# A new hand-written order of the recurrence steps in a fused GLA and RWKV-7 layer

## The chip, the core and the metric

The kernel runs on one core of one Trainium2 chip. The metric is the device time of one launch in microseconds (us), as the median of repeated runs. TensorE runs the matmuls (PE in the profile, PEld for its weight loads), VectorE is DVE, ScalarE is ACT, GpSimd is POOL, SyncE is SP and issues most of the DMAs. Each engine executes its own list of instructions strictly in the order in which the program lists them, and the lists are tied together by semaphores.

## The reference

One layer with two groups of heads side by side, for a prompt of 4096 tokens and for 8 short streams of 16 tokens. The part that this change touches is the RWKV-7 group:

```python
p = einsum('btd,dc->btc', rms_norm(x, norm_pre), w_in)          # projections
xm = p_shift + mu * (prev - p_shift)                            # token shift
w = exp(-0.606531 * sigmoid(w0 + tanh(wd) @ w_up)); a = sigmoid(a0 + ad @ a_up)
# per token, state S (value x key), 8 heads of 64:
S_t = S_{t-1} (diag(w_t) - kk_t^T (a_t*kk_t)) + v_t^T k_t ;  y_t = S_t r_t
# then GroupNorm, bonus term, SiLU gate, output projection, RMSNorm, residual
x = x + rms_norm(concat(o_gla, o_rwkv) @ w_out, norm_post)
```

The inner loop is evaluated in chunks of 64 tokens: within a chunk a triangular system is solved with small matrices, between chunks only the state S is handed on.

## The kernel before

A first phase (`gla_phase`, up to about 1000 us) does the GLA group and is not touched. The second (`rwkv_phase`) runs over blocks of 256 tokens: block 0 is the 8 streams, blocks 1 to 16 the prompt (`LAST` = 16). A block has 4 chunks (block 0 has 2). In the body of block b three things are woven together:

- the chunks of block b, which form a serial chain through the state;
- the projection of block b+2, in *pieces*: `x12`, `x4`, `x6`, `x0`, `x2`, `x8`, `x10` are the groups of output columns, and one piece is 8 fp16 matmuls of 128x128 by 256 columns (L1616). A body has 39 pieces. They depend on nothing in the chunks and so can be put wherever TensorE would wait;
- from block 15 on, where no projection is left, pieces of the output projection (`out`, 4 matmuls of 512 columns), in the places of later pieces. They need `w_out`, which is loaded and split into two fp16 parts in four portions in the body of block 15, in the lists of SP, ACT and DVE at the first four `out` points.

The steps of chunk q on TensorE, with those of the other engines that release them:

- `meet` (L1765, L1749) multiplies the state; DVE `zc` (L2221) adds; `unknowns` (L1779) needs it;
- `unknowns` is copied out by DVE `even` (L2235) and ACT `odd` (L1942); `advance` (L1790, L1803) needs both; DVE `next` (L2243, L2245) makes the new state, which the next `meet` needs, and ACT `keep_y` takes the output;
- ahead of the chain, for chunk q+1: `scores` (L1695), masked by DVE `masked` (L2195); `turn` (L1706, L1709), copied by ACT `turned`; `solve` (L1719, and L1726, which for the first chunk of a block also needs DVE's transpose `TD` of the inverted blocks, L2203); DVE `keep_w`; `join` (L1736), copied by `join_o` and `join_e`.

The inverses of a block are made by a chain of their own: matmuls `xs0`, `xs1` (L1660), DVE `strict` (L2174), four DMAs to DRAM (L1415), one back (L1423), `invert` on POOL, 61 instructions (L1557 to L1561), one DMA out (L1428), four into `TT` (L1436), and DVE's transpose L2203, placed at `keep_w:4`, for the `solve` of the next block's first chunk. SP issues these in its list between gate loads and stores.

Small steps use parts of the TensorE array: `64*64`, `128*64` or `32*32` in the profile; pieces, `centre`, `variance` and the head sums (`kn`, `bs`) use it whole (`128*128`); `lwa` (L1643) uses `64*128`. The order of all steps is written by hand, one string for each engine; `body_jobs` expands it for each block. `x4*3` is three pieces of x4, a leading `-` means the block one earlier, and `out` is a point at which side engines take their steps of the output projection.

Of the kernel before, what the change touches and what calls it, by code (L numbers as in the profile page):

```python
# [256 lines left out]
def gla_phase(nc, t, c):  # L257
# [719 lines left out]


PE_BODY = """
    meet:0 scores:1 x12*3 -xs0 -xs1 unknowns:0 turn:1 x4 out x4*3 solve:1 advance:0 join:1 x4*2 -bs0 -bs2 meet:1  # L980
    out scores:2 centre:0 x6*3 unknowns:1 turn:2 x6*2 out x6 variance:0 lwa0 solve:2 advance:1 join:2 x0*4 out
    meet:2 scores:3 x0*2 lwa2 x2 unknowns:2 turn:3 x2*2 out x2*2 solve:3 advance:2 join:3 x2 kn0 kn2 x8 meet:3
    out scores:4 x8*5 unknowns:3 turn:4 centre:1 x10 out x10*2 solve:4 advance:3 join:4 x10*3 variance:1 out
""".split()
ACT_BODY = """
    -deviation:1 taken:x12 -high:1 odd:0 tanh_w out turned:1 z1:1 keep_y:0 join_e:1 taken:x4 out centred:0
    squares:0 odd:1 turned:2 out taken:x6 deviation:0 z1:2 keep_y:1 join_e:2 tanh:lw0 tanh:la0 out squares:2
    high:0 taken:x0 tanh:lw2 tanh:la2 odd:2 turned:3 out gamma keep_y:2 z1:3 join_e:3 taken:x2 rnorm:0 out
    rnorm:2 taken:x8 odd:3 turned:4 centred:1 out z1:4 keep_y:3 join_e:4 taken:x10 load_h out
""".split()  # L990
DVE_BODY = """
    -mixed:x10 -normed:1 masked:1 zc:0 -gated:1 mixed:x12 even:0 -strict:0 out -strict:1 -low:1 keep_w:1 next:0
    join_o:1 -bonus:0 mixed:x4 out zc:1 -bonus:2 masked:2 even:1 out mixed:x6 keep_w:2 normed:0 next:1 join_o:2
    gated:0 out zc:2 low:0 masked:3 mixed:x0 decay out even:2 keep_w:3 next:2 join_o:3 clamp:0 mixed:x2 clamp:2
    out zc:3 k_factor masked:4 unit:0 unit:2 k_prime even:3 mixed:x8 out beta a keep_w:4 next:3 join_o:4 rkk out
""".split()
POOL_BODY = "-kappa -r -invert".split()
SP_BODY = """
# [1398 lines left out]
```

## Time and profile before

| what | value |
|---|---|
| median of 3 runs | 2613.44 us (2612.7 to 2614.9) |
| profiled execution, its time and its span | 2613.44 us, 2611.7 us |
| TensorE busy over the span | 2480.8 us (95%) |
| DVE, ACT, POOL busy | 1295.8, 1330.2, 623.7 us |
| mean granted TensorE clock | 0.975 |

The busy time of TensorE counts a matmul from its start to its modelled end, so successive matmuls overlap, and what limits TensorE must be read from the distance of their starts. The granted clock is a share of 2.4 GHz; 0.5 is 1.2 GHz.

### The profile page before, as it was taken

The numbers are of one execution on the slowest core, as the hardware profiler recorded it, in microseconds if no ns is written. First come the engines' busy times: TensorE is split into PE (matmuls) and PEld (weight loads), VectorE is DVE, ScalarE is ACT, GpSimd is POOL, SyncE is SP. The second block draws the span as 40 slices with busy tenths as digits, with TensorE's granted clock in tenths as the row PEclk, the third lists the DMA queues.
The fourth block names the chain that finished last, engine by engine and source line by source line (L and its number), as shares of the span: only waits on it lengthen the run. The fifth ranks groups of instructions, "written<-read, shape, count | busy, mean of one in ns | idle before, by whom it ended". The sixth has DMA issues, their size and how long they took to land.

```text
span 2611.7 us, 70434 instructions
## 1 busy us (share of the span) xinstructions
PE 2480.8 (95%) x30628; PEld 1891.0 (72%) x30628; DVE 1295.8 (50%) x2646; ACT 1330.2 (51%) x2368; POOL 623.7 (24%) x1104
## 2 busy tenths in 40 slices
PE   4899999999999995979999999999999997899998
PEld 4677777777777775768888888888888885544443
DVE  4333344433333324456667666776776765442222
ACT  6345566556555544335555555555555553343332
POOL 0000000000000001245555555555555554100000
PEclk9799999999999997989999999999999997999999
DMA  4112222122111112102122212222122214245444
GB/s 188 57 56 76 75 71 66 62 74 89 60 58 53 41 41 76 47 16 72 59 67 67 67 55 67 67 67 59 49 64 56 61 51 146 82 143 159 152 145 137
DMA packets 171027, 202.47 MB, mean 78 GB/s; under 512 B 90080, under 2 KB 125216, under 8 KB 166368
## 3 DMA queue, kind: packets, MB, share of 16 engines
q1 hardware_dynamic: 166352, 180.66, 22.2%
q10 hardware_dynamic: 4368, 17.30, 1.9%
q8 instruction: 243, 3.98, 0.6%
q14 instruction: 64, 0.52, 0.1%
HBM read 117.65 MB, written 80.28 MB: 76 GB/s over the span
## 4 chain that ended last, share of the span: by engine, by line
PE 47%; DVE 4%; POOL 4%; ACT 2%; DMA 2%; issue 1%; SPq 1%; DVEq 0%; POOLq 0%
PE r_d L1616 30%; POOL r_inv L1559 2%; POOL r_inv_tmp L1557 2%; PE r_d L1671 2%; PE r_RZ L1790 2%; PE r_A L1695 1%; PE r_RZ L1765 1%; PE r_A L1719 1%; PE r_d L1643 1%; PE r_d L1660 1%; PE r_RZ L1779 1%; PE r_RY L1803 1%; PE r_d L1817 1%; PE r_RY L1749 1%; PE r_B L1736 1%
## 5 line engine op out<-in xcount | busy, mean ns | idle before, releaser
L1616 PE MATMUL r_d<-r_hT,w_hi 128*128 128x256 f16 (+1 forms) x3536 | 583.4, 272 | 15.2 <-DMA r_hT<-scratch_hT 15.2
L567 PE MATMUL d<-hT,w_hi 128*128 128x256 f16 (+1 forms) x3264 | 525.9, 270 | 1.4 <-DVE hT L840 1.4
L1616 PE MATMUL r_d<-r_hT,w_lo 128*128 128x256 f16 (+1 forms) x1768 | 475.6, 272 | 0.0
L567 PE MATMUL d<-hT,w_lo 128*128 128x256 f16 (+1 forms) x1632 | 436.6, 270 | 0.0
L1616 PEld LDWEIGHTS r_d<-r_hT,w_hi 128*128 128x128 f16 x3536 | 336.7, 99 | 82.4 <-issue 24.3
L567 PEld LDWEIGHTS d<-hT,w_hi 128*128 128x128 f16 x3264 | 315.6, 98 | 51.1 <-issue 12.5
L1557 POOL TENSOR_TENSOR r_inv_tmp<-r_inv 64x30 f32<-64x30 f32 (+14 forms) x480 | 251.6, 524 | 290.5 <-DMA r_inv<-scratch_blocks 254.1
L1616 PE MATMUL r_d<-w_hi,r_ops 128*128 128x512 f16 x1056 | 317.4, 381 | 2.1 <-DVE w_lo L2286 1.7
L1559 POOL TENSOR_TENSOR r_inv<-r_inv,r_inv_tmp 64x30 f32<-64x30 f32 (+14 forms) x480 | 268.9, 560 | 37.6
L1506 POOL MEMSET r_run_s<- 128x128 f16 x1 | 0.2, 205 | 1000.9 <-POOLq L266 1000.9
L1882 ACT ACTIVATE r_praw<-r_d,r_sc 128x256 f32<-128x256 f32 (+1 forms) x221 | 92.5, 467 | 240.9 <-PE r_d L1616 240.8
L1616 PE MATMUL r_d<-w_lo,r_ops 128*128 128x512 f16 x528 | 201.0, 381 | 0.0
L1616 PEld LDWEIGHTS r_d<-w_hi,r_ops 128*128 128x128 f16 x1056 | 103.1, 98 | 129.1 <-issue 7.7
L1616 PEld LDWEIGHTS r_d<-r_hT,w_lo 128*128 128x128 f16 x1768 | 174.3, 99 | 25.6 <-issue 5.2
L567 PEld LDWEIGHTS d<-hT,w_lo 128*128 128x128 f16 x1632 | 160.4, 98 | 17.4
L567 PE MATMUL d<-w_hi,hT 128*128 128x512 f16 x528 | 157.0, 379 | 0.0
L2093 DVE SCALAR_TENSOR_TENSOR r_ops<-r_d,r_sc,r_praw 128x256 f32<-128x256 f32 (+1 forms) x204 | 87.8, 472 | 109.4 <-ACT r_praw L1882 106.9
L2006 ACT ACTIVATE r_xb<-r_d 128x512 f32<-128x512 f32 x66 | 39.5, 598 | 194.1 <-PE r_d L1616 194.1
L2297 DVE TENSOR_TENSOR r_ops<-r_d,w_hi 128x512 f32<-128x512 f32 x66 | 45.6, 691 | 183.0 <-ACT r_xb L2006 182.9
L558 PE MATMUL tr<-diag,x_tok 128*128 128x128 f32 x528 | 74.0, 285 | 36.5 <-DVE diag L832 36.5
L1567 POOL TENSOR_TENSOR r_ops<-r_ops,r_gin 128x1024 f32<-128x1024 f32 (+1 forms) x17 | 38.9, 2290 | 264.5 <-DVE r_scr L2149 264.5
L567 PE MATMUL d<-w_lo,hT 128*128 128x512 f16 x264 | 100.1, 379 | 0.0
(270 smaller groups left out, 4737.6 us busy)
## 6 DMA issues: line engine op xcount, KB each, us to landing
x_tok<-in_x SPq DMA_DIRECT2D x33, 512.0 KB, 4.3
r_ops<-in_x SPq DMA_DIRECT2D x33, 512.0 KB, 4.2
out_y<-r_ops SPq DMA_DIRECT2D x33, 512.0 KB, 2.9
scratch_hT<-hT SPq DMA_DIRECT2D x16, 1024.0 KB, 6.8
r_hT<-scratch_hT ACTq DMA_DIRECT2D x16, 1024.0 KB, 4.8
scratch_mg<-m_hl SPq DMA_DIRECT2D x33, 256.0 KB, 2.0
r_zr<-scratch_zr SPq DMA_DIRECT2D x33, 256.0 KB, 3.3
r_bon<-scratch_bonus SPq DMA_DIRECT2D x33, 256.0 KB, 3.9
```

The lines of the kernel that those rows point to most:

```text
L558: mm = pe.matmul(tr_bank[half][:, k * P:(k + 1) * P], x_tok[:, tile % 2, (4 * half + k) * P:(4 * half + k + 1) * P], diag[:, tile % 2, :], ...
L567: mm = pe.matmul(out, lhs(k, a, w), rhs(k, a, w), start=(n == 0), stop=(n == len(terms) - 1))
L1557: step(pool.tensor_tensor(tmp, inv[0:n, 0:u, u:u + 1].to_broadcast([n, u, w]), inv[0:n, u:u + 1, u + 1:32].to_broadcast([n, u, w]), ALU.mult))
L1559: step(pool.tensor_tensor(inv[0:n, 0:u, u + 1:32], inv[0:n, 0:u, u + 1:32], tmp, ALU.add))
L1567: pool.tensor_tensor(plane(b, K_), plane(b, K_), gin[:, :, 0:n], ALU.mult).then_inc(*kap_ok.up(b))
L1616: mm = pe.matmul(out, lhs(k, a, w), rhs(k, a, w), start=(m == 0), stop=(m == 3 * KT - 1))
L1671: mm = pe.matmul(out[:, g * n:(g + 1) * n], headsum[:, :], scr[:, g0 + g, 0:n], start=True, stop=True)
L1790: mm = pe.matmul(half(RZ, 0)[hrows(h), g, :], bu[:, s, h, 0, g, :], uv(h, g), start=True, stop=True)
L1882: ins = act.activation(out[:, g], src[:, g], ACT.Identity, scale=par_s("mu", g0 + g))
L2006: act.activation(o_junk[h], bank_of(("out", tile, h))[:, :], ACT.Square, accum_out=st[:, tile % 2, h:h + 1]).then_inc(*os_ok.up(tile))
L2093: dve.scalar_tensor_tensor(out=out[:, g], in0=pair[:, g], scalar=par_s("mu1", g0 + g), in1=before[:, g], op0=ALU.mult, op1=ALU.add).then_i ...
L2297: dve.tensor_tensor(t_c[:, h * 512:(h + 1) * 512], bank_of(("out", tile, h))[:, :], npost[:, h * 512:(h + 1) * 512], ALU.mult).then_inc(*o ...
```

## The change

The steps are the same; their order is another, on TensorE, ACT and DVE. The lists of POOL and SP stay. On TensorE `advance` of a chunk now comes ahead of `turn` of the next one instead of behind `solve`; `unknowns` comes one piece (or `centre`) after `scores`; and pieces that stood together are dealt out between the steps. DVE and ACT follow: `zc` opens the body ahead of `mixed` and `masked`, `even` comes earlier, and `decay`, `k_factor` and `rnorm` lie elsewhere among the chunk's steps.

```diff
--- before.py
+++ after.py
@@ -977,22 +977,23 @@
 
 
 PE_BODY = """
-    meet:0 scores:1 x12*3 -xs0 -xs1 unknowns:0 turn:1 x4 out x4*3 solve:1 advance:0 join:1 x4*2 -bs0 -bs2 meet:1
-    out scores:2 centre:0 x6*3 unknowns:1 turn:2 x6*2 out x6 variance:0 lwa0 solve:2 advance:1 join:2 x0*4 out
-    meet:2 scores:3 x0*2 lwa2 x2 unknowns:2 turn:3 x2*2 out x2*2 solve:3 advance:2 join:3 x2 kn0 kn2 x8 meet:3
-    out scores:4 x8*5 unknowns:3 turn:4 centre:1 x10 out x10*2 solve:4 advance:3 join:4 x10*3 variance:1 out
+    meet:0 scores:1 x12 unknowns:0 x12*2 advance:0 turn:1 -xs0 -xs1 out x4*2 solve:1 x4*3 join:1 x4 -bs0 -bs2
+    out meet:1 scores:2 centre:0 unknowns:1 x6*2 advance:1 turn:2 x6*2 out x6*2 solve:2 variance:0 lwa0 join:2
+    x0*4 out meet:2 scores:3 x0 unknowns:2 x0 lwa2 advance:2 turn:3 x2*2 out x2*2 solve:3 x2*2 join:3 kn0 kn2 x8
+    meet:3 out scores:4 x8 unknowns:3 x8*2 advance:3 turn:4 x8*2 out centre:1 x10*2 solve:4 x10*2 join:4 x10*2
+    variance:1 out
 """.split()
 ACT_BODY = """
-    -deviation:1 taken:x12 -high:1 odd:0 tanh_w out turned:1 z1:1 keep_y:0 join_e:1 taken:x4 out centred:0
-    squares:0 odd:1 turned:2 out taken:x6 deviation:0 z1:2 keep_y:1 join_e:2 tanh:lw0 tanh:la0 out squares:2
-    high:0 taken:x0 tanh:lw2 tanh:la2 odd:2 turned:3 out gamma keep_y:2 z1:3 join_e:3 taken:x2 rnorm:0 out
-    rnorm:2 taken:x8 odd:3 turned:4 centred:1 out z1:4 keep_y:3 join_e:4 taken:x10 load_h out
+    odd:0 taken:x12 turned:1 tanh_w out -high:1 z1:1 keep_y:0 join_e:1 taken:x4 out centred:0 odd:1 squares:0
+    turned:2 out keep_y:1 taken:x6 z1:2 deviation:0 join_e:2 tanh:lw0 out tanh:la0 squares:2 high:0 odd:2
+    taken:x0 tanh:lw2 tanh:la2 turned:3 out keep_y:2 gamma z1:3 join_e:3 taken:x2 out rnorm:0 rnorm:2 odd:3
+    keep_y:3 turned:4 out taken:x8 centred:1 z1:4 join_e:4 taken:x10 load_h deviation:1 out
 """.split()
 DVE_BODY = """
-    -mixed:x10 -normed:1 masked:1 zc:0 -gated:1 mixed:x12 even:0 -strict:0 out -strict:1 -low:1 keep_w:1 next:0
-    join_o:1 -bonus:0 mixed:x4 out zc:1 -bonus:2 masked:2 even:1 out mixed:x6 keep_w:2 normed:0 next:1 join_o:2
-    gated:0 out zc:2 low:0 masked:3 mixed:x0 decay out even:2 keep_w:3 next:2 join_o:3 clamp:0 mixed:x2 clamp:2
-    out zc:3 k_factor masked:4 unit:0 unit:2 k_prime even:3 mixed:x8 out beta a keep_w:4 next:3 join_o:4 rkk out
+    zc:0 -mixed:x10 masked:1 even:0 -normed:1 mixed:x12 -strict:0 out -gated:1 -strict:1 next:0 keep_w:1 -low:1
+    join_o:1 -bonus:0 out mixed:x4 zc:1 -bonus:2 masked:2 even:1 next:1 out keep_w:2 mixed:x6 join_o:2 normed:0
+    out gated:0 zc:2 masked:3 even:2 low:0 mixed:x0 next:2 decay out keep_w:3 join_o:3 clamp:0 clamp:2 k_factor
+    out zc:3 mixed:x2 even:3 masked:4 unit:0 next:3 unit:2 k_prime out mixed:x8 keep_w:4 beta join_o:4 a rkk out
 """.split()
 POOL_BODY = "-kappa -r -invert".split()
 SP_BODY = """
```

## Rows read from the trace of the kernel before

**Rows 1.** Windows: us, then PE, PEld, DVE, ACT, POOL busy, PEclk, DMA share, GB/s.

```profile
1200.00:2150.00 950.00, 948.09 (x16849) 792.92 (x16848) 661.90 (x1392) 549.06 (x1009) 514.44 (x871) 1.00 0.21 61
2150.00:2320.00 170.00, 142.44 (x2106) 91.12 (x2104) 85.08 (x161) 69.40 (x132) 39.15 (x63) 0.88 0.37 116
```

**Rows 2.** Waits of TensorE in the steady blocks: us in total, times, longest.

```profile
PE r_B L1726 <- DVE r_TD L2203: 1.5, 3, 0.8
```

**Rows 3.** Line L1765, the first half of meet, blocks 1 to 15: first, last start.

```profile
L1765 PE MATMUL r_RZ<-r_S,r_ops x912: 218/218/268, 1179.6 to 2162.9; 64*64 64x64 f32 x183
```

**Rows 4.** Waits of TensorE from 2150 us on: us in total, times, longest.

```profile
PE r_RZ L1779 <- DVE r_Zc L2221: 11.8, 3, 5.6
...
PE r_B L1726 <- DVE r_TD L2203: 3.2, 1, 3.2
```

**Rows 5.** Timeline of TensorE: start, us, engine, line; pieces, unknowns, turn.

```profile
1501.22 0.38 PE L1616 MATMUL r_d<-r_hT,w_hi 128*128 128x256 f16 x2
1501.53 0.62 PE L1779 MATMUL r_RZ<-r_Zc,r_TT 64*64 64x64 f32 x13
1501.94 0.27 PE L1706 MATMUL r_A<-r_ident,r_ops 64*64 64x64 f32 x1
```

**Rows 6.** Timeline of TensorE: the end of turn and a piece.

```profile
1502.87 0.22 PE L1709 MATMUL r_B<-r_ident,r_ops 64*64 64x64 f32 x1
1503.02 0.28 PE L1616 MATMUL r_d<-r_hT,w_lo 128*128 128x256 f16 x1
```

**Rows 7.** Timeline of TensorE: unknowns alone, then centre.

```profile
2297.51 0.68 PE L1779 MATMUL r_RZ<-r_Zc,r_TT 64*64 64x64 f32 x16
2298.12 0.70 PE L1817 MATMUL r_d<-r_yT,r_centre 128*128 128x512 f32 x1
```

**Rows 8.** Timeline of TensorE: from the 32-row part of solve to advance.

```profile
1507.23 0.44 PE L1726 MATMUL r_B<-r_TD,r_sxq 32*32 32x32 f32 x16
1507.60 0.69 PE L1790 MATMUL r_RZ<-r_bu 128*64 128x64 f32 x16
```

**Rows 9.** Groups of DVE in the steady blocks: busy us, mean ns.

```profile
L2221 DVE TENSOR_TENSOR r_Zc<-r_RZ,r_Z 128x256 f32<-128x256 f32 x54 | 22.6, 419 | 0.5
L2235 DVE COPY r_bu<-r_RZ 64x256 f32<-64x256 f32 x54 | 21.9, 405 | 41.5 <-PE r_RZ L1779 41.5
```

**Rows 10.** Timeline of TensorE: meet, scores and pieces at a body's head.

```profile
1530.34 0.68 PE L1765 MATMUL r_RZ<-r_S,r_ops 64*64 64x64 f32 x16
...
1531.21 0.32 PE L1695 MATMUL r_A<-r_ops 64*64 64x128 f32 x1
...
1532.30 0.39 PE L1616 MATMUL r_d<-r_hT,w_hi 128*128 128x256 f16 x2
```

**Rows 11.** Timeline of DVE: strict in that body.

```profile
1538.64 1.27 DVE L2174 TENSOR_TENSOR r_xb<-r_d,r_mask_p 128x512 f32<-128x512 f32 x2
```

**Rows 12.** Timeline of ACT: the two halves of rnorm.

```profile
1511.00 1.28 ACT L1916 ACT_TABLE_LOAD   x1
...
1515.65 0.72 ACT L1921 ACTIVATE r_ops<-r_ops,consts 128x512 f32<-128x512 f32 x1
```

**Rows 13.** Timeline of SP: the inverses out to DRAM and back.

```profile
1539.94 1.90 SPq L1415 DMA_DIRECT2D scratch_blocks<-r_xb  x4
...
1543.85 0.48 SPq L1423 DMA_DIRECT2D r_inv<-scratch_blocks  x1
```

**Rows 14.** Timeline of SP: the finished inverses out and into TT.

```profile
1586.11 0.50 SPq L1428 DMA_DIRECT2D scratch_inverse<-r_inv  x1
1589.03 1.95 SPq L1436 DMA_DIRECT2D r_TT<-scratch_inverse  x4
```

**Rows 15.** DMA issues of the steady blocks: KB each, median us to landing.

```profile
r_TT<-scratch_inverse SPq DMA_DIRECT2D x52, 64.0 KB, 2.3
```

**Rows 16.** Timeline of DVE: the transpose of the inverses.

```profile
1594.31 0.71 DVE L2203 STREAM_TRANSPOSE r_TD<-r_TT 128x512 f32<-128x512 f32 x1
```

**Rows 17.** What DVE's transpose waited for in the steady blocks: us, times.

```profile
  DMA r_TT<-scratch_inverse: 0.9, 2
```

## The prediction

> **What bounds the kernel now.** I read the page's busy shares first, then the windows of the phase that changes, then the waits of TensorE there, and last its timeline at single steps. From 1200 to 2150 us, TensorE is busy for 948.1 of 950 us at full granted clock, while DVE has 662, ACT 549 and POOL 514 [rows 1]. Nearly all its waits there are the 1.5 us of `solve` for the transpose of the inverses [rows 2]. A body takes 70.2 us: the first half of `meet`, four times in a body, starts first at 1179.6 in block 1, and last, in block 15 and within its 0.5 us, at 2162.9, 14 bodies later [rows 3]. So a new order can't win anything in the steady blocks by hiding latency: there is none left to hide. What sets the time there is how densely TensorE's own list issues. Idle time is found only at the ends: 27.6 us (170 less 142.4) from 2150 to 2320, where the mean clock is 0.88 [rows 1], so some 41 us of it ran at 1.2 GHz; the largest waits are those of `unknowns` for `zc`, 11.8 us, and of `solve` for the transpose, 3.2 [rows 4].
>
> **What it costs to go from whole-array steps to small ones and back.** Inside a run of pieces a matmul starts 0.11 us after the one before (the pair that starts at 1501.22 lasts 0.38, one alone 0.27, so the second starts at 1501.33). The first small matmul of `unknowns` then starts at 1501.53, 0.20 behind it: 0.09 more than a pitch [rows 5]. Inside small runs a matmul starts each 0.03 us (16 of `unknowns` in 0.41, from 1501.53 to 1501.94 [rows 5]); from the last of `turn` to the next piece it is 0.15 [rows 6], 0.09 to 0.12 more than a pitch, by pairs or singly. An additional run of small steps thus costs 0.18 to 0.21 us. A second reading: `unknowns`, with `turn` right behind it, takes 0.41 us [rows 5]; with a whole-array step behind it, it takes 0.61, from 2297.51 to 2298.12 [rows 7]. That is 0.20 for the exit and lost overlap, and with the entry of the next small run 0.29. On the other side, some changes fall inside a small run and are paid for already: from the 32-row part of `solve` to `advance` the last start, near 1507.47, and the next, 1507.60, are 0.13 apart [rows 8]. I take 0.20 us for a run, near the first reading, and keep 0.15 and 0.29 as bounds.
>
> **The count.** I went through the TensorE string and marked each stretch of small steps (`meet`, `scores`, `unknowns`, `turn`, `solve`, `advance`, `join`, `xs`, `lwa`) between whole-array ones (pieces, `out`, `kn`, `bs`, `centre`, `variance`). Before, a chunk has three such stretches, [meet scores] [unknowns turn] [solve advance join], and `lwa2` one more: 13 in a body. After, a chunk has five, [meet scores] [unknowns] [advance turn] [solve] [join], with `lwa2` joined to an advance: 20. Blocks 1 to 14 are full bodies; with the other tokens left out as the expansion does, block 0 goes from 9 to 12, block 15 from 9 to 11, block 16 from 11 to 16, and the opening stays at 5. In all 216 stretches become 324, 108 more. 108 x 0.20 = 21.6 us; by the bounds 16 to 31. The numbers of matmuls, copies and DMAs don't change.
>
> **What the new order does to the waits of the steady blocks.** Covers get shorter where a step waits. `zc` (0.42 us [rows 9]) formerly had `scores` and three pieces and `xs` over it in chunk 0; now it has `scores`, 1.09 us (1531.21 to 1532.30 [rows 10]), and one piece, 0.97, after the 0.87 of `meet` [rows 10], the first half of which suffices for `zc` to start. DVE takes it first, so about 1 us is left over. `even` (0.41 [rows 9]) and `odd` have two pieces, 1.8 us, over them; DVE has `masked` ahead, two operations like the two of `strict`, 1.27 [rows 11], which start when `scores` ends and so are done just as `unknowns` is. Neither stalls by my times. The tightest place on ACT is `rnorm`, 5.4 us (1511.00 to 1516.37 [rows 12]), now ahead of `odd:3`: it begins some 1.8 us after `join:3` and `advance:3` comes some 8 after it, so half a us or less is spare. In return the path from `advance` to the next `meet` gets longer cover, which had needed none. Cost taken: nothing; if `odd:3` slips half a us in each body, 7 us.
>
> The chain of the inverses is near its limit already. In one body `meet:0` starts at 1530.34 [rows 10], `strict` ends at 1539.91, +9.6 [rows 11]; SP sends the blocks out and reads them back, issued at 1543.85 [rows 13]; POOL inverts; SP writes the result at 1586.11 and issues the last load of `TT` at about 1590.6 [rows 14], which lands 2.3 later [rows 15], near 1593, and the transpose runs at 1594.31 [rows 16]. In this body 1.3 us are spare; over 13 bodies the transpose waited for the load in two, 0.9 us [rows 17]. Now `xs` comes behind `unknowns`, `advance` and `turn`, about 3 us later; `strict` is then less held up by `mixed` and `gated`, and I find it 1.9 us later after `meet:0`. The `solve` that needs the result comes 1.4 later (an `advance`, 1.08, in front of it, less one piece, 0.88, and six more stretches, 1.2). So the chain loses 0.5 us of slack, and with zero to 2 us of it a body should wait 0.3 us on average: 4 us over the 14, of which TensorE is all late.
>
> **The ends.** Block 0: `zc` is four operations there and has one piece over it, two stalls of 0.3; `advance:2` waits behind a `mixed` on DVE, about 1; a wait for the transpose of block 1, which stood behind `beta` and `a` on DVE, goes. Nought to one us, I take 0.5. Block 15 has no pieces until `x2`, and the `w_out` portions hold ACT and DVE. They set when `out` can begin. `strict:1`, and behind it on SP the second portion, come half a us later; the fourth portion no longer has `gated:0` ahead of it and ends 1 to 2 us earlier, but `gated:0` then stands ahead of `zc:2`. Nothing net. The transpose for block 16 stays late as before, 3 to 4 us. In the head of block 16 `zc:0` no longer waits behind `normed` and `masked`: I make that wait, a part of the 11.8 us [rows 4], some 3 us shorter, and win 1 later. Sum for the ends: -3.5 us.
>
> Sum: 21.6 + 4 - 3.5 = +22 us. The profiled execution took 2613.44 us, the median of the runs shown, with 1.7 us outside its span. Forecast: 2613.4 + 22 = **2635 us**, its own range 2624 to 2646.
>
> **The rivals.** Faster, by the last chunks: where idle time and half clock cost most, the shorter path through `unknowns` and `advance` could let block 15 run ahead. At stake are 27.6 us of idle time and, of 41 us at half clock, up to 20 [rows 1]. If half of it, 24 us, goes, and a stretch costs only 0.1 us (11 us), the time is 2600. It decides from the point where the last chunks give back more than the stretches cost. Against it: `w_out` and the inverse for block 16, which the order hardly moves, set most of that time. Chance 0.15.
>
> No change: TensorE's start times are then bound by something that goes on under the change of shape (weight loads, which go ahead), the distances I read being an artefact of single places, and the ends cancel: 2613 us. Against it the same 0.09 at each entry that I looked at. Chance 0.10.
>
> More waits: the chain of inverses and `odd:3` both late in each body, by 1 and 0.5 us beyond my 4: 14 x 1.5 = 21 on top, 2656 us. For it speaks the slack of nearly zero [rows 17]. Chance 0.15.
>
> A full drain at each change: a small matmul's modelled time is 0.22 us [rows 6]. If each of the two changes of a stretch waited for all of it, a stretch would cost (0.22 - 0.11) + (0.22 - 0.03) = 0.30 us, 108 of them 32 us, and the time 2646. The distances of 0.20 and 0.15 [rows 5, 6] speak for less. Chance 0.10. The Trainium skill, "TensorEngine Tiling (Array Packing)", section "Tiling Modes", says that a change of the tiling mode, not of the tile alone, drains TensorE; the trace agrees that such a change costs something, and puts it at 0.09 to 0.12 us each.
>
> **How the numbers follow.** Forecast 0.50, drain 0.10, waits 0.15, no change 0.10, faster 0.15. Slower by over 0.2% (5.2 us, about what a measurement of this kernel can tell from no change): 0.75; within it 0.10; faster 0.15. The range leaves out most of the faster case and the upper part of the waits: 2609 to 2650.
>
> **What would show it.** TensorE still busy over 99% from 1200 to about 2160 us at clock 1.00, with few us of waits, and yet a body of 71.5 to 72 us instead of 70.2 between two `meet:0`; distances of 0.20 and 0.15 us at each new entry and exit; `unknowns` with a piece behind it 0.6 us; waits of `solve` for L2203 of 4 to 6 us in place of 1.5. I am wrong if the body stays at 70.2 us (the price of a stretch), if waits for L2221, L2235 or L1942 appear in steady blocks (the covers), or if the window from meet:0 of block 15 to the last `join` is shorter by more than 10 us (the ends).

## The result, and the profile after

The changed kernel takes 2659.05 us (median of 4 runs, 2656.6 to 2660.01) against 2613.07 us (4 runs, 2611.42 to 2614.9) of the kernel before: ratio 1.0174, interval [1.0156, 1.0192]. It is slower by 46 us. I had forecast slower, by 22, and 2659 lies above the range of 2609 to 2650. In the profiled kernel each line number behind the changed strings is one higher than before: L1779 is now L1780, L2235 is L2236.

The page of the kernel after, its span and the busy time of each engine:

```profile
span 2659.6 us, 70432 instructions
...
PE 2509.6 (94%) x30628; PEld 1894.0 (71%) x30628; DVE 1350.8 (51%) x2646; ACT 1322.5 (50%) x2368; POOL 621.7 (23%) x1104
```

Its windows, with the columns of [rows 1]:

```profile
1200.00:2150.00 950.00, 933.80 (x16293) 762.98 (x16291) 689.62 (x1347) 517.56 (x962) 483.75 (x823) 1.00 0.21 59
2150.00:2320.00 170.00, 143.83 (x2320) 104.03 (x2320) 94.99 (x177) 75.22 (x140) 71.30 (x121) 0.87 0.31 93
```

TensorE was idle for 1.9 us in the steady 950 us before [rows 1]; now it is for 16.2. DVE is busy for 28 us more, though it completes fewer instructions (1347 against 1392): some of its instructions last longer. The clock there is 1.00 as before, so the clock plays no part in these blocks. The waits of TensorE from 1200 us to 2180 account for the idle time in one row:

```profile
PE r_RZ L1791 <- DVE r_bu L2236: 16.1, 13, 1.2
```

One wait of 1.24 us in each body: `advance:0` waits for `even:0`. The wait for the transpose [rows 2], which I had expected to grow, is gone. Line L1766, the first half of `meet`, gives the length of a body:

```profile
L1766 PE MATMUL r_RZ<-r_S,r_ops x912: 218/218/267, 1180.4 to 2201.7; 64*64 64x64 f32 x183
```

By its starts one by one, block 1 begins at 1180.4 and block 15 14 bodies later at 2201.3: 72.92 us a body, against 70.21 before. From there to the end it is 458.4 us, against 449.3. So of the traces' +47.9 us the head has 0.8, the steady bodies 37.9 and the tail 9.1. The profiled execution took 2661.38 us, 2.3 above the median.

### The profile page after: what moved, and what is told of

The parts are those of the page before. It is cut to its first block and busy times, and to the rows that moved or that the text cites. A ratio compares the mean times of both kernels' runs of the same rounds, so it can differ in the third digit from the quotient of the medians.

```text
span 2659.6 us, 70432 instructions
## 1 busy us (share of the span) xinstructions
PE 2509.6 (94%) x30628; PEld 1894.0 (71%) x30628; DVE 1350.8 (51%) x2646; ACT 1322.5 (50%) x2368; POOL 621.7 (23%) x1104
## 5 line engine op out<-in xcount | busy, mean ns | idle before, releaser
L1617 PE MATMUL r_d<-r_hT,w_hi 128*128 128x256 f16 (+1 forms) x3536 | 595.4, 272 | 14.9 <-DMA r_hT<-scratch_hT 14.9
L2007 ACT ACTIVATE r_xb<-r_d 128x512 f32<-128x512 f32 x66 | 39.3, 595 | 192.8 <-PE r_d L1617 192.8
L2298 DVE TENSOR_TENSOR r_ops<-r_d,w_hi 128x512 f32<-128x512 f32 x66 | 45.5, 691 | 175.9 <-ACT r_xb L2007 175.8
L1959 ACT ACTIVATE r_bu<-r_A 128x512 f32<-128x512 f32 x66 | 39.4, 598 | 141.0 <-PE r_B L1710 141.0
```

Of the source, the lines that this page charges most:

```text
L1617: mm = pe.matmul(out, lhs(k, a, w), rhs(k, a, w), start=(m == 0), stop=(m == 3 * KT - 1))
L1959: act.activation(bu[:, q % 2, h].rearrange("p a g t -> p (a g t)"), bk[:, :], ACT.Copy).then_inc(*bu_ok.up(q))
L2007: act.activation(o_junk[h], bank_of(("out", tile, h))[:, :], ACT.Square, accum_out=st[:, tile % 2, h:h + 1]).then_inc(*os_ok.up(tile))
L2298: dve.tensor_tensor(t_c[:, h * 512:(h + 1) * 512], bank_of(("out", tile, h))[:, :], npost[:, h * 512:(h + 1) * 512], ALU.mult).then_inc(*o ...
```

## Who is late: two tiny copies on DVE

The timeline of DVE in one steady body of the kernel after (start, us, engine, line, shapes; in brackets the idle time ahead):

```profile
1691.68 0.42 DVE L2222 TENSOR_TENSOR r_Zc<-r_RZ,r_Z 128x256 f32<-128x256 f32 x1 [0.20 <-PE r_RZ L1766]
1692.02 1.92 DVE L2090 COPY r_praw<-r_carry 128x2 f32<-128x2 f32 x1
1693.98 0.88 DVE L2094 SCALAR_TENSOR_TENSOR r_ops<-r_d,r_sc,r_praw 128x256 f32<-128x256 f32 x2
1694.78 1.31 DVE L2099 COPY r_carry<-r_praw 128x2 f32<-128x2 f32 x1
1696.00 0.68 DVE L2196 TENSOR_TENSOR r_sxq<-r_A,r_mask_p 128x512 f32<-128x512 f32 x1
1696.60 0.68 DVE L2196 TENSOR_TENSOR r_sxq<-r_B,r_mask_p 128x512 f32<-128x512 f32 x1
1697.20 0.40 DVE L2236 COPY r_bu<-r_RZ 64x256 f32<-64x256 f32 x1
```

POOL in the same stretch:

```profile
1691.57 2.35 POOL L1568 TENSOR_TENSOR r_ops<-r_ops,r_gin 128x1024 f32<-128x1024 f32 x1 [14.52 <-DVE r_scr L2150]
1693.88 2.18 POOL L1574 TENSOR_TENSOR r_ops<-r_ops,r_gam 128x1024 f32<-128x1024 f32 x1
```

And what TensorE makes of it:

```profile
1697.66 0.69 PE L1791 MATMUL r_RZ<-r_bu 128*64 128x64 f32 x16 [1.24 <-DVE r_bu L2236]
```

From `zc:0` on DVE never looks idle here, so no wait is recorded for it. But `mixed:x10` copies two columns in 1.92 us and two in 1.31. The first copy ends at 1693.94, as POOL's first multiply does (1691.57 + 2.35 = 1693.92); the second at 1696.09, where POOL's second ends (1696.06). Then come `masked` and, last, `even:0`. The two copies are 2.9 us longer than 2 x 0.16, and what is left of that after all cover is the 1.24.

The kernel before has the same copies and the same multiplies. Its DVE at the head of a body:

```profile
1528.86 0.17 DVE L2089 COPY r_praw<-r_carry 128x2 f32<-128x2 f32 x1
1530.53 0.88 DVE L2093 SCALAR_TENSOR_TENSOR r_ops<-r_d,r_sc,r_praw 128x256 f32<-128x256 f32 x2 [1.51 <-ACT r_praw L1882]
1531.32 0.16 DVE L2098 COPY r_carry<-r_praw 128x2 f32<-128x2 f32 x1
```

and its POOL:

```profile
1529.03 2.35 POOL L1567 TENSOR_TENSOR r_ops<-r_ops,r_gin 128x1024 f32<-128x1024 f32 x1 [12.40 <-DVE r_scr L2149]
1531.34 2.19 POOL L1573 TENSOR_TENSOR r_ops<-r_ops,r_gam 128x1024 f32<-128x1024 f32 x1
```

The first copy started 0.17 us ahead of POOL's first multiply, the second 0.02 ahead of the second one: both were 0.16 us long. Both POOL's multiply and DVE's list go on from the same `rkk` (L2149). Before, the copy stood right behind it and so came first. Now `zc:0`, which waits for `meet:0`, stands between them, with 0.20 us of idle time and 0.42 of its own, and POOL has begun when the copy's turn comes.

The sign stood in the trace of the kernel before. Its group of second copies from 1200 to 2150 us (busy us, mean ns of one, idle time):

```profile
L2098 DVE COPY r_carry<-r_praw 128x2 f32<-128x2 f32 x77 | 17.8, 231 | 0.0
```

The mean is 0.23 us and not 0.16. From 1170 us on, those that start while POOL is idle take at most 0.16 us; those that start while it runs an instruction, in `invert` for the most part, take up to 0.57.

## The experiments

The body is the mean from `meet:0` of block 1 to that of block 15; the tail is what follows. Each ratio is against the kernel before on the same chip (medians 2613.17 to 2613.65 for the experiments). Bodies and tails are of the one profiled execution each. The tails of after and e1, which have the same order and the same hold-up, differ by 2.2 us, so differences of that size between tails say little.

| label | median us | ratio, interval | stretches | body | tail |
|---|---|---|---|---|---|
| before | 2613.07 | 1 | 216 | 70.21 | 449.3 |
| after | 2659.05 | 1.0174 [1.0156, 1.0192] | 324 | 72.92 | 458.4 |
| e1_copy_as_max | 2660.76 | 1.0178 [1.0164, 1.0192] | 324 | 72.97 | 456.2 |
| e2_mixed_behind_even | 2639.48 | 1.0098 [1.0085, 1.0112] | 324 | 71.61 | 454.5 |
| e3_split_unknowns_turn | 2632.85 | 1.0074 [1.0061, 1.0086] | 279 | 71.32 | 453.6 |
| e4_new_order_from_15 | 2620.43 | 1.0029 [1.002, 1.0038] | 223 | 70.08 | 455.2 |
| e5_old_order_mended | 2603.81 | 0.9962 [0.9949, 0.9974] | 200 | 69.97 | 444.2 |
| e6_copy_from_psum | 2637.76 | 1.0094 [1.0079, 1.011] | 324 | 71.57 | 454.5 |
| e7_pool_behind_even | 2650.44 | 1.014 [1.0126, 1.0154] | 324 | 72.50 | 457.4 |
| e8_split_advance_join | 2621.84 | 1.0028 [1.0018, 1.0039] | 279 | 70.59 | 451.1 |
| e9_ends_deviation_behind_out | 2611.02 | 0.9992 [0.9983, 1.0001] | 223 | 70.09 | 451.6 |
| e10_old_order_mended_2 | 2604.24 | 0.9961 [0.9948, 0.9973] | 200 | 69.95 | 443.3 |
| e11_new_order_both_mended | 2628.82 | 1.0056 [1.0042, 1.007] | 324 | 71.59 | 447.4 |

### The two copies

**e1.** The changed kernel; the two copies become another kind of instruction, the maximum of the value with itself.

```diff
-dve.tensor_copy(front, kept).then_inc(*carry_ok.up(b))
+dve.tensor_tensor(front, kept, kept, ALU.max).then_inc(*carry_ok.up(b))
...
-dve.tensor_copy(kept, last).then_inc(*carry_ok.up(b))
+dve.tensor_tensor(kept, last, last, ALU.max).then_inc(*carry_ok.up(b))
```

> The new order, with nothing moved. Only the two tiny copies of `mixed` on DVE (128x2, from and to SBUF) are written as a tensor_tensor maximum of the value with itself, which gives the same numbers. In the trace of the changed kernel these two copies, when they start while one of POOL's two long multiplies (L1568, L1574) runs, last 1.92 and 1.31 us instead of 0.16, until that multiply ends; `masked` and `even:0` stand behind them on DVE, and `advance:0` waits 1.24 us in each body (16.1 us in 13). Theory A, the copy waits for POOL as an instruction of its kind: the two take 0.2 us, the wait for L2236 in the steady blocks falls from 16 to under 2 us, and the time falls from 2659 by about 16 to 2643 us. Theory B, DVE is held up there by SBUF traffic or simply by the order, whatever the instruction: the maxima last as long, nothing changes, 2659 us.

Measured: no gain. DVE of e1:

```profile
1690.46 1.92 DVE L2090 TENSOR_TENSOR r_praw<-r_carry 128x2 f32<-128x2 f32 x1
...
1693.20 1.31 DVE L2099 TENSOR_TENSOR r_carry<-r_praw 128x2 f32<-128x2 f32 x1
```

The maximum reads both its inputs from SBUF, and is held to the hundredth as long as the copy. So what is held is not the copy as a kind of instruction.

**e2.** The changed kernel; `mixed:x10` goes behind `even:0`.

```diff
-    zc:0 -mixed:x10 masked:1 even:0 -normed:1 mixed:x12
+    zc:0 masked:1 even:0 -mixed:x10 -normed:1 mixed:x12
```

> The new order with one DVE step moved: `mixed:x10` now stands behind `even:0` instead of ahead of `masked:1`; the instructions are the same. Theory A: `even:0` no longer has the two held-up copies in front of it, and the wait of `advance:0` goes, about 16 us less, 2643 us, while the copies themselves, now later, may be held up or not without cost. Rival, the two pieces between `unknowns:0` and `advance:0` are too short a cover in any case: at most the 2.9 us of the copies are moved and more than half of the 16 us of waits stay, 2651 us or more.

Measured: 19.6 us less than after. The waits for `even:0` are gone; 0.8 us for the transpose are all that TensorE waits from 1200 to 2150. The body is 1.31 us shorter, the wait it lost was 1.24. In its new place the first copy still takes 1.13 us or more under POOL's second multiply, and nothing waits for it. The rival, that two pieces are too short a cover in any case, is out.

**e6.** The changed kernel in its own order; one operand of each copy now comes from PSUM (0 times a value of the projection, plus the value to be kept).

```diff
-dve.tensor_copy(front, kept).then_inc(*carry_ok.up(b))
+dve.wait_ge(d_full.sem, d_full.at(ROUND_NO[b, r], 1))
+dve.wait_ge(praw_ok.sem, praw_ok.at(b, 2 * k + 1 if k else 1))
+dve.scalar_tensor_tensor(out=front, in0=end, scalar=0.0, in1=kept, op0=ALU.mult,
+                         op1=ALU.add).then_inc(*carry_ok.up(b))
...
-dve.tensor_copy(kept, last).then_inc(*carry_ok.up(b))
+dve.scalar_tensor_tensor(out=kept, in0=end, scalar=0.0, in1=last, op0=ALU.mult,
+                         op1=ALU.add).then_inc(*carry_ok.up(b))
```

> The new order; the two tiny copies of `mixed` for blocks 1 to 16 are a scalar_tensor_tensor, 0 times a value of the PSUM bank plus the value to be copied, and so have only one input from SBUF; the first one also waits for the matmuls and for ACT's copy, both done already in the head of a body. The maximum of a value with itself, with two inputs from SBUF, was held up as the copy was (1.92 and 1.31 us). If an instruction is held up when it needs DVE's second way into SBUF, which POOL uses, this form takes 0.2 us under POOL's multiply, as L2094 does, which also reads one input from PSUM and is never held up; the wait of `advance:0` goes and the time is 2659 - 16 = 2643 us. If any tiny operation on SBUF is held up there, 1.9 and 1.3 us again and 2659.

Measured: 2637.76 us. DVE of e6, and under it POOL:

```profile
1680.40 0.15 DVE L2092 SCALAR_TENSOR_TENSOR r_praw<-r_d,r_carry 128x2 f32<-128x2 f32 x1
1680.59 0.88 DVE L2097 SCALAR_TENSOR_TENSOR r_ops<-r_d,r_sc,r_praw 128x256 f32<-128x256 f32 x2
1681.39 0.15 DVE L2102 SCALAR_TENSOR_TENSOR r_carry<-r_d,r_praw 128x2 f32<-128x2 f32 x1
...
1683.00 0.42 DVE L2240 COPY r_bu<-r_RZ 64x256 f32<-64x256 f32 x1 [0.27 <-PE r_RZ L1780]
```

```profile
1679.95 2.36 POOL L1568 TENSOR_TENSOR r_ops<-r_ops,r_gin 128x1024 f32<-128x1024 f32 x1 [14.52 <-DVE r_scr L2154]
1682.28 2.17 POOL L1574 TENSOR_TENSOR r_ops<-r_ops,r_gam 128x1024 f32<-128x1024 f32 x1
```

POOL's first multiply started 0.45 us earlier and runs throughout, nothing has changed places, and both operations take 0.15 us. So it is not the length of DVE's list: an operation of this size was held when all that it reads is in SBUF, and not when one operand is in PSUM. The kind of instruction changed with the operand, so e6 by itself doesn't part the two. The traces do, for two kinds. A COPY from SBUF was held, and here `even:0`, a COPY from PSUM (L2240), takes its usual 0.42 us under POOL's second multiply. The maximum, a TENSOR_TENSOR from SBUF alone, was held, and `zc:0`, a TENSOR_TENSOR with one operand in PSUM, took 0.42 under POOL's first in all 14 bodies of the changed kernel (1691.68 above). The SCALAR_TENSOR_TENSOR from SBUF alone wasn't tried.

**e7.** The changed kernel; POOL's two multiplies wait for `even:0`.

```diff
+                if b >= 2:
+                    pool.wait_ge(ue_ok.sem, ue_ok.at(first_chunk(b - 1), 1))
                 pool.wait_ge(rkk_ok.sem, rkk_ok.at(b, 4))
                 pool.wait_ge(gam_ok.sem, gam_ok.at(b, 2))
                 pool.tensor_tensor(plane(b, K_)
```

> The new order on TensorE, ACT and DVE untouched, copies untouched; POOL's two long multiplies (L1568, L1574) for blocks 2 and on wait for `even:0` of the body and so run behind it. If POOL is what holds the copies up, they take 0.16 us, `even:0` is done 2.9 us earlier, the 16 us of waits go, 2643 us; later DVE instructions that fall under the multiplies may be held up instead, `mixed:x12` and the copies in it, without cost for TensorE. If the hold-up has another cause (a DMA, the time in the body), the copies stay long and the time is 2659.

Measured: the copies last 0.16 us and the wait of `advance:0` is gone, but the kernel is at 2650.44, not near e2. DVE of e7, and POOL:

```profile
1683.69 0.16 DVE L2092 COPY r_praw<-r_carry 128x2 f32<-128x2 f32 x1
...
1684.68 0.16 DVE L2101 COPY r_carry<-r_praw 128x2 f32<-128x2 f32 x1
...
1687.33 4.55 DVE L2271 TENSOR_SCALAR r_yT<-r_yT,r_sc,r_lnb_s 128x128 f32<-128x128 f32 x4
```

```profile
1686.79 2.36 POOL L1570 TENSOR_TENSOR r_ops<-r_ops,r_gin 128x1024 f32<-128x1024 f32 x1 [16.85 <-DVE r_bu L2238]
1689.10 2.19 POOL L1576 TENSOR_TENSOR r_ops<-r_ops,r_gam 128x1024 f32<-128x1024 f32 x1
```

The multiplies now meet the four operations of `normed`, from SBUF to SBUF, which take 1.12 us in the kernel before and 4.55 here. `strict` stands behind them, and the chain of the inverses with it: from `meet:0`, `strict` ends at 12.42 us here and at 11.06 in e6. The expectation that this would cost TensorE nothing was wrong (waits from 1200 to 2180 us):

```profile
PE r_B L1729 <- DVE r_TD L2206: 9.8, 9, 2.7
```

Moving the meeting moved the loss. It also shows that the chain of the inverses was indeed near its limit, as the prediction had it.

The runs agree: POOL's multiplies hold DVE, in each case on operations that take all their input from SBUF, and none with an operand in PSUM was held. It is not the whole condition. Once, in e7, a copy of a single column started 0.38 us before the end of POOL's first multiply (1183.26 to 1185.62) and took no longer than elsewhere; what frees it no run tries:

```profile
1185.24 0.14 DVE L2101 COPY r_carry<-r_praw 128x1 f32<-128x1 f32 x1
```

The Trainium skill, "SBUF — State Buffer", section "SBUF: two separate sides", says that VectorE and GpSimd share one pair of ports under an exclusive lock, which VectorE needs in its two-port modes or with two SBUF inputs (the latter only against a GpSimd operation that reads SBUF), and that the later one is blocked for the whole instruction of the first. The traces agree: 1.92 and 1.31 us for a 0.16 us copy, each to the end of POOL's multiply, and 0.15 with a PSUM operand. What the runs show is which operations were held and until when; that a shared port is the reason is the page's account.

### The price of a stretch

**e3.** The kernel before, and nothing but one piece between `unknowns` and `turn` in each chunk (the same for the other three): 63 stretches more.

```diff
-unknowns:0 turn:1 x4 out x4*3
+unknowns:0 x4 turn:1 out x4*3
```

> The old order with one piece put between `unknowns` and `turn` in each chunk, taken from those just behind `turn` (for the last chunk, from those ahead of `unknowns`). That is one stretch of small steps more in each chunk, four in a body, some 60 in all, and no wait in the steady blocks is expected. If a stretch costs 0.20 us as I predicted: +12 us, 2625. If it costs 0.29 as the single place with `unknowns` alone gave: +17 us, 2630, a body of 71.3 us. If stretches are free and the whole loss of the change comes from waits: 2613 us.

**e8.** The same, with the piece between `advance` and `join` (one of four places).

```diff
-advance:0 join:1 x4*2 -bs0
+advance:0 x4 join:1 x4 -bs0
```

> The old order with one piece between `advance` and `join` in each chunk, taken from those behind `join`: 63 stretches more, as many as in the run that split `unknowns` from `turn`, which cost 19.2 us, 0.30 each. If every stretch costs the same whatever it is made of: 2613 + 19 = 2632 us. If what costs is each change of the shape in which the array is used: `advance` (128x64) and `join` (32x32) already differ in shape, their starts are 0.16 us apart, and in its place come an exit of 0.15 and an entry of 0.20 less a pitch of 0.11, 0.08 us more for each: 2613 + 5 = 2618 us. No wait expected.

Measured: e3 +19.2 us over 63, 0.30 each; e8 +8.5 over 63, 0.135 each. By the bodies alone, four stretches each, it is 0.28 and 0.10; the rest lies in the heads and tails. TensorE is busy for 949.8 and 949.5 of 950 us and waits for none or 0.3: in the steady blocks the whole cost lies in the distances. So a stretch has no one price. Between `unknowns` and `turn`, both `64*64`, a piece brings two new changes of shape. Between `advance` and `join` there was one already, `128*64` to `32*32`, and only part is new; for that case the expectation of e8 had worked out 0.08. In the new order, free of the hold-up (e6), a body has 7 stretches more and is 1.36 us longer: 0.19 each, between the two. The timeline of the kernel after shows my second reading [rows 7] again, in a steady body, `unknowns` with a piece behind it:

```profile
1640.35 0.68 PE L1780 MATMUL r_RZ<-r_Zc,r_TT 64*64 64x64 f32 x16
1640.96 0.39 PE L1617 MATMUL r_d<-r_hT,w_hi 128*128 128x256 f16 x2
```

The distance is 0.61 us, as at 2297.51.

### The ends

The largest waits of TensorE from 2170 us on in the kernel after (total, times, longest), to be read beside [rows 4]:

```profile
PE r_RZ L1780 <- DVE r_Zc L2222: 13.0, 3, 5.2
PE r_B L1737 <- DVE r_Wt L2209: 5.4, 2, 5.1
PE r_RZ L1791 <- DVE r_bu L2236: 5.3, 4, 3.1
PE r_d L1617 <- DVE r_ops L2298: 3.9, 1, 3.9
PE r_B L1727 <- DVE r_TD L2204: 1.3, 1, 1.3
```

The fourth row was 0.4 us long before. More than half of the growth goes back to the one ACT edit that I had not priced: `deviation:1` now stands ahead of the last `out` point (e11, below, has the row at 1.8). ACT in the last blocks:

```profile
2343.23 1.28 ACT L1982 ACT_TABLE_LOAD   x1
2348.17 0.66 ACT L1984 ACTIVATE r_d<-r_d,consts 128x512 f32<-128x512 f32 x1 [3.65 <-PE r_d L1823]
2348.86 0.58 ACT L1986 ACTIVATE r_d<-r_d 128x512 f32<-128x512 f32 x1
2349.46 1.28 ACT L2012 ACT_TABLE_LOAD   x1
2350.76 0.29 ACT L2014 ACTIVATE r_st<-r_st,consts 128x1 f32<-128x1 f32 x1
...
2367.23 0.66 ACT L1984 ACTIVATE r_d<-r_d,consts 128x512 f32<-128x512 f32 x1 [5.76 <-PE r_d L1823]
```

Twice ACT stands idle in `deviation` until `variance` (L1823) is done, and the squares and factors of the output (L2007, L2014), on which DVE's L2298 and so TensorE wait, stand behind it.

**e4.** The old order up to block 14, the new one of TensorE, ACT and DVE from block 15 on.

```diff
+    if b >= LAST - 1:
+        if b == LAST - 1 and table is ACT_BODY:
+            yield "deviation", tile_of(b - 1, 0)
+        table = {id(PE_BODY): PE_BODY_LATE, id(ACT_BODY): ACT_BODY_LATE, id(DVE_BODY): DVE_BODY_LATE}.get(
+            id(table), table)
```

> The old order up to block 14, the new order of TensorE, ACT and DVE for blocks 15 to 17 alone. The traces put 8.9 us of the loss of 46 into the time from `meet:0` of block 15 on. If these belong to the new order of the last blocks (`keep_w:1` behind the second portion's copies, `gated:0` ahead of `zc:2`, `zc:0` of block 16 behind the output steps): 2613 + 8 = 2621 us. If they are an after-effect of the steady blocks (another phase of DMAs and clock): 2613 us within 3. The prediction had the ends at -3.5 us: 2609.

Measured: +6.8 us, with steady bodies of 70.08. The ends are dearer under the new order, where I had them cheaper.

**e9.** e4 with `deviation:1` behind the last `out` point.

```diff
-join_e:4 taken:x10 load_h deviation:1 out
+join_e:4 taken:x10 load_h out deviation:1
```

> The kernel with the new order from block 15 on (2620.4 us), with one ACT token moved: `deviation:1` stands behind the last `out` point of a body instead of ahead of it. There ACT waits in `deviation` for `variance`, with the output's squares and scale behind it (6.2 us in the trace of the changed kernel, and 8.3 in the next tile), so that DVE's `out_done` and the next `zc:0` or `o_scaled` come late. If that is where the new order loses at the ends: the wait of L1617 for DVE's scaled output, 3.9 us, and part of the 3.1 us of `zc` in the head of block 16 go, and the time falls by 4 to 6, to 2615 us. If the loss lies in front of the first `out` piece (waits for L2209 and L2222 behind the portions of w_out): 2620 us.

Measured: 9.4 us below e4 by the medians, but the tail of its trace is only 3.6 us shorter. The head, which the edit hardly touches, was 3.1 shorter in this execution. So the direction is clear, the size lies between 4 and 9.

**e11.** The changed kernel with the copies of e6 and the edit of e9.

> The whole new order with both mendings: the tiny copies of `mixed` with an operand from PSUM, and `deviation:1` behind the last `out` point. TensorE's list, and so its 108 additional stretches of small steps, is that of the changed kernel. If the loss of 46 us is these three things and no more, what is left is the price of the stretches: by 0.20 us each 2613 + 21.6 = 2635 us, which is what I predicted for the change, or, from the first mending's 2637.8 less the 4 to 9 us that the second gave, 2629 to 2634. If the mendings don't add up (the one hiding the other), 2637 or more.

Measured: 8.9 us below e6, and here the tail shows it: 454.5 to 447.4. That is 1.9 below the kernel before, although 7 of the stretches lie there. What is left of the change is +15.2 us, interval 11 to 18, with bodies 1.38 us longer. Of TensorE's waits in the tail, the 3.1 us for `zc:0` in the head of block 16 are gone, that for DVE's L2302 (L2298 above) falls from 3.9 to 1.8, and the one for the transpose rises from 0.9 to 3.2.

The tails of before, after, e6 and e11, with the columns of [rows 1]:

```profile
2162.50:2611.70 449.20, 414.10 (x3213) 209.77 (x3212) 159.12 (x289) 156.29 (x318) 37.79 (x63) 0.95 0.44 140
2201.20:2659.60 458.40, 420.82 (x3213) 213.61 (x3212) 160.42 (x292) 155.52 (x318) 39.44 (x63) 0.94 0.43 137
2180.00:2634.50 454.50, 417.29 (x3213) 211.10 (x3212) 159.43 (x292) 155.55 (x318) 39.35 (x63) 0.95 0.44 139
2182.10:2629.60 447.50, 414.23 (x3213) 209.30 (x3212) 159.38 (x292) 155.67 (x318) 39.46 (x63) 0.96 0.44 141
```

So the ends differ in more than the waits. From before to after TensorE is idle for 2.5 us more and busy for 6.7 more with as many matmuls, at a mean granted clock of 0.94 against 0.95. From e6 to e11 the idle time falls by 3.9 us, the busy time by 3.1, and the clock rises to 0.96.

### A faster kernel from what was read

**e5.** The kernel before with three edits: one stretch less in the third chunk, `zc:0` ahead of `masked:1` but behind `mixed:x10`, and in the list of SP two `out` points earlier (the second ahead of the gate's load and store, the third ahead of `bonus_out`).

```diff
-x0*2 lwa2 x2 unknowns:2 turn:3 x2*2 out
+x0*2 lwa2 unknowns:2 turn:3 x2*3 out
...
-    -mixed:x10 -normed:1 masked:1 zc:0 -gated:1
+    -mixed:x10 zc:0 masked:1 -normed:1 -gated:1
...
-    out -blocks_out -get_gate:1 -put_m:1 out -blocks_in -bonus_out out out get_gate:0
+    out -blocks_out out -get_gate:1 -put_m:1 -blocks_in out -bonus_out out get_gate:0
```

> The old order with three small moves. TensorE: the last piece ahead of `unknowns:2` goes behind `turn:3`, so that `lwa2` and `unknowns:2` are one stretch (12 in a body instead of 13). DVE: `zc:0` and `masked:1` stand right behind `-mixed:x10`, ahead of `-normed:1`. SP: the second `out` point right behind `blocks_out`, and the third ahead of `bonus_out`. By the price of a stretch, 16 fewer at 0.2 to 0.3 us: -3 to -5 us. By the ends: `zc` of block 16 no longer waits 4 us behind `normed` (-3), and the second and third portion of `w_out` are asked for 2 to 3 us earlier, of which I expect -2 to -4 at the first `out`. In all 2613 - 9 = 2604 us. Risk: `zc:0` now stands between the two copies of `mixed:x10` and POOL's multiplies no differently than before, so no hold-up in the steady blocks; if one came, as in the changed kernel, `even:0` has three pieces and `xs` in front and hides it.

Measured: 2603.81 us, ratio 0.9962, faster than both kernels, and within a us of the 2604 that I had worked out. Bodies give 14 x 0.24 = 3.4 us, the tail 5.1. The three edits were not run one by one, so what each gives is not shown. TensorE's waits from 2150 us on in e5:

```profile
PE r_B L1726 <- DVE r_TD L2203: 6.3, 1, 6.3
PE r_RZ L1765 <- DVE r_S L2245: 4.5, 1, 4.5
...
PE r_RZ L1779 <- DVE r_Zc L2221: 2.8, 2, 1.9
```

`unknowns` waits 2.8 us for `zc` where it had waited 11.8 [rows 4], and part of that came back as a wait for the transpose, 6.3 in place of 3.2.

**e10.** e5 with the blocks read back ahead of the gate's loads and stores.

```diff
-    out -blocks_out out -get_gate:1 -put_m:1 -blocks_in out -bonus_out out get_gate:0
+    out -blocks_out out -blocks_in -get_gate:1 -put_m:1 out -bonus_out out get_gate:0
```

> The mended old order (2603.8 us) with SP's `blocks_in` ahead of `get_gate:1` and `put_m:1`. In its trace `solve` of block 16 waits 6.3 us for the transpose, and SP issued three DMAs in 2.9 us between `w_out`'s second portion and the read of the blocks. If the read goes 2 us earlier, so do the inverse and the end: 2602 us. If the wait is merely moved, because other things come last there: 2604 us. In the steady blocks the read goes 1.9 us earlier too, which nobody waits for in this order.

Measured: the wait for the transpose falls from 6.3 to 3.8 us, and the time stays, 2604.24 (0.9961). Shortening this wait alone doesn't move the end.

## Why the prediction was wrong

**What bounds the kernel: right.** TensorE's list sets the time, and there was no latency to hide: nothing in the runs with the new order in the steady bodies came out faster.

**The price of a stretch: right in sum, too smooth in kind.** 0.20 us forecast; 0.19 and 0.20 by the bodies of e6 and e11, so 98 stretches make 19 us of the steady bodies' 38. A single split costs 0.28 or 0.10 by the bodies, by whether a change of shape stood there already. My second reading, 0.29, was right for the first case; I had put the spread down to two readings of one price. That the mean over this order is the 0.20 I took for every stretch is in part luck.

**"Neither stalls by my times": the step that failed.** I had taken nothing for the cover of `even`, and it costs 1.35 us a body, 18.9 in 14 (after against e6; 21 us by the medians). In the tail it is 1.7 to 3.9, by the tail of e1 or of after. I had counted ahead of `even:0` only `masked`, when `mixed:x10` stands there too. With the times that its operations have while POOL is quiet, 2 x 0.16 and 0.88 us, it would have done no harm, as e6 shows. What did harm is that its two copies now fall under POOL's multiplies, which my reckoning didn't look at. The signal was named in the prediction: waits for L2235 in steady blocks. The rival "more waits" gave 2656 us, close to the measured time, but by the transpose and `odd:3`; neither waits. It is right in size alone.

**The chain of the inverses: the loss of slack was not there.** +4 us forecast, and the waits of 1.5 us went to nothing. Measured from `meet:0` over 13 bodies, `strict` ends 2.8 us later than before (12.37 against 9.57) and the `solve` that needs the transpose starts, at its earliest, 2.9 later (67.50 against 64.59). I had 1.9 and 1.4. Without the hold-up (e6) it is 1.5 and 1.6 (11.06 and 66.20), and the waits are 0.4. So the slack is what it was, with the hold-up and without. That there is little of it was read rightly, as e7 shows, where `strict` ends at 12.42 and `solve` is due at 66.20.

**The ends: -3.5 forecast.** The traces have +0.8 and +9.1, of which the 10 stretches there are 2. `deviation:1` costs 7.1 (e6 to e11), in idle and in busy time, the hold-up 1.7 to 3.9. With both mended the tail is 1.9 us shorter, 3.3 without its 7 stretches: that agrees with the -4 that I had worked out for block 15 and 16, as far as tails can tell that scatter by 2, and a term that was missing outweighs it.

**The drain** as priced, 0.30 for each stretch, fits e3 alone (0.30 by the medians, 0.28 by the bodies). Over the whole change it would make the bodies 2.1 us longer, and e6 has 1.36.

The ledger by the medians: 15.2 (stretches less the gain at the ends, e11), 8.9 (`deviation:1`, e6 to e11), 21.3 (the hold-up, after to e6): 45.4 of 46.0. As e6 and e11 are steps on one way, these must add up; what bears out the single terms is e2, which takes off 19.6 by another edit for the hold-up, and e9, which takes 9.4 off e4 for `deviation:1`.

## What to carry to other kernels

A duration read from the trace holds for the company in which it was read: before an operation of VectorE is moved, look at what GpSimd does at its new time, above all where all its operands are in SBUF. Where an engine's list is reordered, go through every instruction ahead of the critical one and every moved wait, the small ones too: here a copy of two columns and a wait that stood on the other side of one token cost more than all that was weighed. And where TensorE is full, keep steps of one shape together: here each piece put between such steps cost 0.1 to 0.3 us.

## What was not expected of the hardware

- A VectorE copy of 128x2 took 1.92 us instead of 0.16 while GpSimd ran a 2.35 us multiply, and shows as busy, not as waiting. Four operations of 1.12 us together took 4.55 in the same way.
- The same two columns with one operand in PSUM took 0.15 us under the same multiply.
- A piece between two steps of equal shape (`64*64`) cost 0.28 us by the bodies, between two of different shape (`128*64` and `32*32`) 0.10.
- Open: e4 and e9 differ by 9.4 us in the medians and by 3.6 in the tails of their traces; which part of the rest belongs to the edit isn't settled.
